# Reading, pooling and sparse attention of a streaming encoder block, planned as one stream

**Trace summary.** The page is one execution under the profiler, slowest core; times in us unless marked ns, Lnnn a source line. Parts: engine busy times, 40 slices in busy tenths (PEclk is TensorE's granted clock), DMA queues, the critical chain, the costliest instruction groups (busy, mean ns, idle before and its releaser), DMA issues.

```text
span 1353.8 us, 22587 instructions; the slowest of 8 cores (1338.6 to 1353.8 us)
## 1 busy us (share of the span) xinstructions
PE 1023.9 (76%) x6493; PEld 549.9 (41%) x6606; DVE 773.8 (57%) x1267; ACT 737.6 (54%) x1382; POOL 509.5 (38%) x860
## 2 busy tenths in 40 slices
PE   2986677788888899999887999989637778878100
PEld 1653233333333344444443444435326556666000
DVE  3656477788997897776531343435762233323595
ACT  4934567678877888888873222236313343332243
POOL 1047566555544545556741000002114343442122
PEclk9998678899998999999998999999857898988655
DMA  9603344466765698886796302036227999998795
GB/s 199 135 1 52 51 67 75 78 95 93 95 94 88 101 106 103 112 104 108 95 133 130 53 1 32 1 106 220 81 70 226 313 320 308 343 292 273 235 335 217
DMA packets 72142, 187.50 MB, mean 139 GB/s; under 512 B 16697, under 2 KB 28473, under 8 KB 65872
## 3 DMA queue, kind: packets, MB, share of 16 engines
q0 software_dynamic: 49136, 87.35, 39.8%
q1 hardware_dynamic: 18272, 86.05, 20.2%
q10 hardware_dynamic: 4608, 12.58, 2.3%
HBM read 222.93 MB, written 88.08 MB: 230 GB/s over the span
## 4 chain that ended last, share of the span: by engine, by line
PE 47%; DMA 14%; issue 12%; DVE 11%; POOL 8%; ACT 6%; POOLq 0%; ACTq 0%; DVEq 0%; SPq 0%
PE ps L1265 8%; DMA R<-u_rows,R 7%; DVE R L1192 4%; DMA R<-y_rows 4%; PE ps L1739 4%; PE ps L997 3%; PE ps L1046 3%; PE ps L1055 3%; PE ps L1054 3%; PE ps L1756 3%; PE ps L1044 3%; PE ps L1617 2%; DMA R<-w_in 2%; PE ps L1259 2%; PE ps L1254 2%
## 5 line engine op out<-in xcount | busy, mean ns | idle before, releaser
L1192 DVE TENSOR_SCALAR_CACHE_REDUCE R<-R 128x272 bf16<-128x272 f32 (+14 forms) x240 | 336.5, 1422 | 82.4 <-POOL R L952 80.9
L1114 ACT ACTIVATE R<-ps,R 128x512 bf16<-128x512 f32 x304 | 209.2, 691 | 58.6 <-PE ps L1046 47.9
L1085 ACT ACTIVATE R<-ps 128x400 bf16<-128x400 f32 (+14 forms) x352 | 158.2, 513 | 23.8 <-PE ps L985 22.5
L949 POOL TENSOR_SCALAR R<-R 128x1 f32<-128x1 f32 x240 | 78.6, 327 | 176.0 <-DVE R L1192 173.3
L997 PE MATMUL ps<-R 128*128 128x400 bf16 (+14 forms) x352 | 104.0, 372 | 49.4 <-POOL R L882 35.2
L1054 PE MATMUL ps<-R 128*128 128x512 bf16 x294 | 113.8, 387 | 21.0 <-ACT R L1122 20.8
L1046 PE MATMUL ps<-R 128*128 128x512 bf16 x304 | 118.0, 388 | 2.7 <-issue 0.9
L1055 PE MATMUL ps<-R 128*128 128x512 bf16 x300 | 115.9, 386 | 1.9 <-ACT R L1122 1.4
L1265 PE MATMUL ps<-R 128*128 128x512 bf16 x504 | 115.6, 380 | 0.5
L1853 DVE COPY R<-ps 128x512 f32<-128x512 f32 x64 | 44.2, 690 | 124.3 <-PE ps L1756 124.1
L1284 DVE TENSOR_TENSOR R<-R,ps 128x512 f32<-128x512 f32 x64 | 43.9, 688 | 119.3 <-ACT R L1274 87.1
(11 more groups left out here) (205 smaller groups left out, 1832.5 us busy)
## 6 DMA issues: line engine op xcount, KB each, us to landing
R<-expert_bf SPq DMA_DIRECT2D x32, 1024.0 KB, 11.0
R<-x SPq DMA_DIRECT2D x32, 512.0 KB, 6.6
expert_bf<-w_eg POOLq DMA_DIRECT2D x32, 512.0 KB, 7.0
expert_bf<-w_eu POOLq DMA_DIRECT2D x32, 512.0 KB, 6.7
expert_bf<-w_ed POOLq DMA_DIRECT2D x32, 512.0 KB, 6.5
R<-expert_bf SPq DMA_DIRECT2D x32, 512.0 KB, 12.0
R<-y_rows SPq DMA_DIRECT2D x16, 1024.0 KB, 29.3
out<-R ACTq DMA_DIRECT2D x16, 512.0 KB, 11.2
```

What stands on the lines that cost most here:

```text
L1085: act.activation(out=rbuf[RBUF_OF[key]][:, 0:c1 - c0], in_=banks[bank_of[key]][:, 0:c1 - c0], func=AF.Relu).then_inc(free_act.sem, 1)
L1114: act.activation(out=pT[g % 4], in_=banks[bank_of[s]][:, 0:512], func=AF.Exp, scale=ATTN_SCALE, bias=negsh[:, p % 2:p % 2 + 1]).then_inc(f ...
L1192: dve.tensor_scalar(out=junk2[p % 2][:, 0:S], in0=score3[p % 3][:, 0:S], scalar1=mids[:, n - 1:n], scalar2=None, op0=ALU.is_ge, op1=ALU.ad ...
```

**Old kernel.**

| what | us |
|---|---|
| time, median of 3 runs (range) | 1364.12 (1361.38 to 1368.37) |
| span of the profiled execution, slowest core | 1353.8 |
| spans of the 8 cores in it | 1338.6 to 1353.8 |
| TensorE busy in the first 700 us | 566.2 |
| ScalarE busy in the first 700 us | 513.9 |
| VectorE busy in the first 700 us | 494.2 |
| GpSimd busy in the first 700 us | 361.8 |
| TensorE busy in the whole span | 1023.9 |

**Computes.**

```python
u = _rmsnorm(h, norm1_g[l])
q, c, iq, ik, iw, pv, gates = jnp.split(u @ w_in[l], split_at, axis=-1)
c = _rmsnorm(c, kv_norm_g[l])                                       # 128 wide
q_abs = jnp.einsum('bthd,chd->bthc', q, w_uk[l])                    # 8 heads of 64 to 128
...
rel = jax.nn.relu(jnp.einsum('bqhd,bsd->bqhs', qi, ik))             # 8 index heads of 32
score = jnp.einsum('bqhs,bqh->bqs', rel, qw)
score = jnp.where(admissible[None], score, -jnp.inf)                # chunk-causal
_, sel = lax.top_k(score, k_top)                                    # 256 keys a query
logits = jnp.einsum('bqhc,bqkc->bqhk', qa, c_sel).astype(jnp.float32) * ATTN_SCALE
p = jax.nn.softmax(logits, axis=-1).astype(c.dtype)
o_lat = jnp.einsum('bqhk,bqkc->bqhc', p, c_sel)
o = jnp.einsum('bqhc,chd->bqhd', o_lat, w_uv)
...
mean = (csg[:, 1:] - lower) / jnp.minimum(pos, float(w))[None, :, None]   # windows 2, 4, 8, 16
outs.append(mean - vg[:, :, g])                                     # then times w_pool, pool_scale
```

**Patch.** The two stages become one list of steps. A small scheduler, run before compilation, gives every step an engine, an estimated duration, a rank, its needs and its PSUM banks, and orders the steps of each engine. Keys and values are projected per head once (64 wide), in place of absorbing each query tile and projecting each output tile. Queries are projected in blocks of 512 rows, stored to DRAM and loaded back per tile into a padded layout. An attention step takes eight heads: two mask products and four logit products into a pair of PSUM banks, one exponential over 1024 columns, then eight products in which the exponentials are the stationary operand and 65 columns move (64 values and a column of ones). The mask, with a bound of the logits added to it, goes into the product without being transposed. The softmax division is on VectorE. ReLU and scores take pairs of heads. The pooling's sliding means are products with banded matrices, of a high and a low bfloat16 part of the values. Counts 5 and 12 of the 16 run on ScalarE as sums of signs. The tile order is changed a little. Cut to its core:

```diff
--- before.py
+++ after.py
...
-ORDER = list(range(0, NT, 2)) + list(range(NT - 1, 0, -2))
-KEYS = [[16] + list(range(ORDER[p] + 1)) for p in range(NT)]
-STEPS = [(p, q, ci) for p in range(NT) for q in range(2) for ci in range(ORDER[p] + 2)]
-FIRST_STEP = {p: STEPS.index((p, 0, 0)) for p in range(NT)}
...
+ORDER = [0] + list(range(1, NT, 2)) + list(range(NT - 2, 0, -2))
...
+PAIR = {(0, 1): 0, (2, 3): 1}
+MISC, SUM, ACC = 6, 7, (4, 5)
+KT_CUTS = [(0, 128)] + [(128 + 512 * b, 640 + 512 * b) for b in range(4)]
...
+        add(('vmm', n), ('PE',), 1.73, rk + 4, [('ut', n)] + ([('vmm', n - 1)] if n else []), banks=many, at=arrive['slab'])
+        add(('vh', n), ('ACT',), 0.53, rk + 4, [('vmm', n)] + ([('pd', n - 2)] if n >= 3 else []))
+        add(('vd', n), ('DVE',), 0.63, rk + 4, [('vh', n)], frees=[('vmm', n)])
+        if n:
+            add(('pd', n), ('PE',), 0.7, rk + 6, [('vd', n), ('vd', n - 1)] + ([('pd', n - 1)] if n > 1 else []), banks=many,
+                at=arrive['more'])
+            add(('dt', n), BOTH, out_f, rk + 6, [('pd', n)] + ([('pp', n - 2)] if n > 2 else []), frees=[('pd', n)])
+            add(('pp', n), ('PE',), 0.23, rk + 6, [('dt', n), ('wp',)], banks=many)
+            add(('po', n), BOTH, out_f, rk + 6, [('pp', n)], frees=[('pp', n)])
+    add(('wk',), ('POOL',), 2.0, -300, at=arrive['mid'])
+    add(('wp',), ('POOL',), 1.3, -299, at=arrive['more'])
...
+            add(('sm', n), ('PE',), 0.1 + w * 0.00042, rs_, needs, banks=[(0, 1), (2, 3)])
+            needs = [('sm', n)] + ([('sr', n - 1)] if n else []) + ([('sd', n - 3)] if n >= 3 else [])
+            add(('sr', n), ('ACT',), 0.14 + 2 * w * 0.000833, rs_, needs, frees=[('sm', n)])
+            needs = [('sr', n), ('dg', p)] + ([('sd', n - 1)] if n else [])
+            add(('sd', n), ('PE',), 0.1 + 2 * w * 0.00042, rs_ - 1, needs, banks=[(7,)] if pair == 0 else None)
+            if pair == 3:
+                needs = [('sd', n)] + ([('fin', p - 3)] if p >= 3 else []) + ([('pad', 2)] if p == 2 else [])
+                add(('sc', p, ch), ('ACT',), 0.1 + w * 0.000833, rs_ - 1, needs, frees=[('sd', n - 3)])
+            item += 1
+        add(('init', p), ('DVE',), 0.2 + S * 0.00104, rc, [('sc', p, ch) for ch in range(len(chunks_of(j)))])
...
+            add(('lg', g), ('PE',), 0.87, ra, needs, banks=[(0, 1), (2, 3)])
+            needs = [('lg', g)] + ([('ex', g - 1)] if g else [('cr', 16), ('xn', 16), ('vmm', 16)]) + ([('vl', 'a', g - 3)] if g >= 3 else [])
+            add(('ex', g), ('ACT',), 0.98, ra, needs, frees=[('lg', g)])
+            needs = [('ex', g)] + ([('vl', 'a', g - 1)] if g else [('one',)] + [('vxe', i) for i in range(17)])
+            add(('vl', 'a', g), ('PE',), 0.27, ra - 80, needs, banks=[(4, 5)] if c == 0 else None)
+            g += 1
+        first = g - (j + 2)
...
+        add(('nm', p), ('DVE',), 0.95, ra - 60, [('vl', 'a', g - 1)] + ([('ot', p - 2)] if p >= 2 else []), frees=[('vl', 'a', first)])
+        add(('ot', p), ('PE',), 0.22, ra - 60, [('nm', p)], banks=one)
+        add(('oc', p), BOTH, out_h, ra - 60, [('ot', p)], frees=[('ot', p)])
+    for i in range(N_CONV):
...
+ACT_N = (5, 12)
+EARLY = -190
+SCORE_LEAD, SEARCH_LEAD = 60.0, 60.0
+GEN_RANK = -140
...
+                elif kind == 'sr':
+                    n = key[1]
+                    p, ch, c0, c1, pair = ITEMS[n]
+                    done(w, 'sm', n)
+                    if n >= 3:
+                        done(w, 'sd', n - 3)
+                    src = v3(doubles[BANKS_OF[('sm', n)][0] // 2][:, 0:1024], 512)
+                    act.activation(out=rbuf[n % 3][:, :, 0:c1 - c0], in_=src[:, :, 0:c1 - c0],
+                                   func=AF.Relu).then_inc(relu.sem, 1)
...
+                elif kind == 'ex':
+                    g = key[1]
+                    done(w, 'lg', g)
+                    if g == 0:
+                        done(w, 'vmm', 16)
+                    if g >= 3:
+                        done(w, 'vl', 'a', g - 3)
+                    act.activation(out=pT[g % 3], in_=v3(doubles[BANKS_OF[('lg', g)][0] // 2][:, 0:1024], 128), func=AF.Exp,
+                                   scale=ATTN_SCALE).then_inc(exped.sem, 1)
...
+                    act.activation(out=junk2[p % 2][:, 0:S], in_=score3[p % 3][:, PAD:PAD + S], func=AF.Sign, scale=-1.0,
+                                   bias=mids[:, n - 1:n], accum_out=cnts[:, n - 1:n]).then_inc(count_act.sem, 1)
...
+                    dve.tensor_scalar(out=mb2[p % 2][:, 0:PAD + S], in0=score3[p % 3][:, 0:PAD + S],
+                                      scalar1=mids[:, NIT:NIT + 1], scalar2=cq[:, p:p + 1],
+                                      op0=ALU.is_lt, op1=ALU.add).then_inc(found.sem, 1)
...
+                    dve.reciprocal(out=rcp.rearrange("p (a b) -> p a b", a=2),
+                                   in_=mk_ap(acc, 64, [[pstep(acc), 128], [512, 2], [65, 4]])).then_inc(divide.sem, 1)
...
+                    for hb in range(2):
+                        last = dve.tensor_tensor(out=v3(osb[p % 2][:, 256 * hb:256 * hb + 256], 64),
+                                                 in0=mk_ap(acc, 512 * hb, [[pstep(acc), 128], [65, 4], [1, 64]]),
+                                                 in1=mk_ap(rcp, 4 * hb, [[pstep(rcp), 128], [1, 4], [0, 64]]), op=ALU.mult)
...
+                    rows, c0 = (16, 576) if n == 1 else (128, 512)
+                    for g in range(4):
+                        o = banks[bk][:, 128 * g:128 * g + 128]
+                        for i, src in enumerate((vh[n % 3], vl[n % 3])):
+                            pe.matmul(o, lhsT=src[:, 128 * g:128 * g + 128], rhs=band[:, 128 * g:128 * g + 128],
+                                      start=(i == 0), stop=False)
+                        for i, src in enumerate((vh[(n - 1) % 3], vl[(n - 1) % 3])):
+                            last = pe.matmul(o[:, 0:16], lhsT=src[0:rows, 128 * g:128 * g + 128],
+                                             rhs=band[0:rows, c0 + 16 * g:c0 + 16 * g + 16], start=False, stop=(i == 1))
+                    last.then_inc(filled.sem, 1)
...
+                    rep = mk_ap(neg_id, 0, [[pstep(neg_id), 128], [0, 4], [1, 128]])
+                    for bk in (b0, b1):
+                        pe.matmul(banks[bk], lhsT=mb2[p % 2][:, 128 * c:128 * c + 128], rhs=rep, start=True, stop=False)
+                    for m in range(4):
+                        o = banks[(b0, b1)[m // 2]][:, 256 * (m % 2):256 * (m % 2) + 256]
+                        last = pe.matmul(o, lhsT=kT[:, m, 128 * c:128 * c + 128], rhs=qpad[p % 2][:, 2 * m:2 * m + 2, :],
+                                         start=False, stop=(m % 2 == 1))
+                    last.then_inc(filled.sem, 1)
...
+                    for h in range(8):
+                        o = banks[4 + h // 4][:, 65 * (h % 4):65 * (h % 4) + 65]
+                        last = pe.matmul(o, lhsT=pT[g % 3][:, h, :], rhs=vx[:, c, 65 * h:65 * h + 65],
+                                         start=(c == 0 and h % 4 == 0), stop=(c == last_c and h % 4 == 3))
+                    last.then_inc(value.sem, 1)
...
-                    mrow = mk_ap(mbT2[p % 2], i * 128, [[pstep(mbT2[p % 2]), 128], [0, 4], [1, 128]])
-                    pe.matmul(banks[bk][:, 0:512], lhsT=cnT[:, kc0:kc0 + 128], rhs=qabs2[p % 2][:, 4 * q:4 * q + 4, :],
-                              start=True, stop=False)
-                    pe.matmul(banks[bk][:, 0:512], lhsT=ident_bf, rhs=mrow, start=False, stop=True).then_inc(full.sem, 1)
...
-                    pe.matmul(banks[ACC_O][:, 0:512], lhsT=ckeys[:, KEYS[p][ci], :], rhs=pT[g % 4], start=first, stop=last)
-                    pe.matmul(banks[ACC_S][:, 0:512], lhsT=ones_bf, rhs=pT[g % 4], start=first,
-                              stop=last).then_inc(value.sem, 1)
...
-            pe_read(pe, w)
-            pe_attend(pe, w)
+            pe_front(pe, w)
...
```

More of the change, by code:

```diff
@@ L88, in chunks_of @@
     return [(c, min(c + w, S)) for c in range(0, S, w)]
-ORDER = list(range(0, NT, 2)) + list(range(NT - 1, 0, -2))
-KEYS = [[16] + list(range(ORDER[p] + 1)) for p in range(NT)]
-STEPS = [(p, q, ci) for p in range(NT) for q in range(2) for ci in range(ORDER[p] + 2)]
-FIRST_STEP = {p: STEPS.index((p, 0, 0)) for p in range(NT)}
+ORDER = [0] + list(range(1, NT, 2)) + list(range(NT - 2, 0, -2))
+PAD = 112
+W0 = T + PAD
 N_CONV = 3 * N_EXP
[L96 to L149, removed]
@@ L152, in score_items, with seen @@
+PAIR = {(0, 1): 0, (2, 3): 1}
+MISC, SUM, ACC = 6, 7, (4, 5)
+KT_CUTS = [(0, 128)] + [(128 + 512 * b, 640 + 512 * b) for b in range(4)]
+def seen(j):
+    return 16 + 128 * (j + 1)
 def score_items(p):
     return [(ch, c0, c1, pair) for ch, (c0, c1) in enumerate(chunks_of(ORDER[p])) for pair in range(4)]
[L156 to L160, removed]
@@ L163, in braid @@
[L163 to L208, removed]
-        else:
[L210 to L249, removed]
@@ new lines, with __init__, add, run @@
+class Planner:
```

(190 more changed lines are left out.)

1373 lines of the change are left out of this document (661 added, 712 removed).

**Estimate beforehand.** TensorE was taken to bound reading and attention: its work falls from about 575 to 520 us, taking about 600 at 87% busy, so the part ends 110 us sooner, the rest unchanged; forecast 1256 us, range 1195 to 1315.

**Outcome.** Slower: a run takes 0.59% more time than it did.

The changed kernel takes 1368.21 us (median of 20 runs) against 1361.03 us for the kernel before on the same chips: a ratio of 1.0059, 95% interval 1.0035 to 1.0083. It is a little slower, where a gain of about 8% was forecast. The profiled execution spans 1362.9 us, against 1353.8. Some executions, whatever the kernel, run at a lower granted clock on one die and take some per cent longer, so beside a median over all executions stands what the undisturbed ones took.

The account below looks back on a forecast made before the run.

Parts of the forecast that it names:

- The work of TensorE: Reading and attention: TensorE bounds this part, and its busy time falls from about 575 to 520 us.
- 280 us of attention products become 228: Attention on TensorE: 304 x 4 x 0.23 = 280 us now; afterwards 152 eight-head steps of 1.5 us, 228 us.
- 30 saved: TensorE: wide query products, and no absorbing, mask transposes or output projections, save some 30 us more.
- 35 added: TensorE: band products, head keys and values and the new bound add about 35 us.
- eight value products of a step: Attention on TensorE: the eight short products of an eight-head step, priced by their weight loads at 0.6 us.
- The work of ScalarE and VectorE: Reading and attention: both engines come down too and end near 460 us each.
- the paired ReLUs: ScalarE: taking ReLUs in pairs saves about 25 us.
- the counts moved: Two of sixteen counts go from VectorE to ScalarE: VectorE drops some 42 us, ScalarE gains about 40.
- With TensorE about 87% busy, 520 us take about 600: Reading and attention: the part takes about 600 us, ending 110 us sooner than near 710; the rest is unchanged.
- Scores and searches begin during the reading, so the weak first 200 us fill up: Reading: one list of steps lets scores and searches start early, filling the weak first 200 us.
- the pooling sums: Late in the reading, pooling sums hold everything up, with TensorE busy only 40.2 of 60 us; VectorE drops them.
- The way to the other side: Shared bank pairs and fixed order stall every engine: part 745 us, kernel 1400; slower by over 0.5% had chance 0.08.

**Why the prediction was wrong.**

**The main cause.** The forecast was 1256 us; measured were 1368.21. The change sends blocks of queries to DRAM and fetches them back tile by tile, and these transfers run beside the conversion of the expert weights. With the conversions in full, a 512 KB store took 21.9 us and a 64 KB load 9.7 us (medians of the first 300 us), against 2.7 and 2.5 us with nearly all conversions cut to a sixteenth. The reading waits for the stores, since their buffers are needed again (ScalarE stood 29.0 us for one). The bound of the logits, the mask and the logits of a tile all wait for its load, and so, in a fixed order, does what stands behind them. On the chain of waits the stores make up 44 us and the loads 81. With the round trip alone taken out (later tiles use the first tiles' queries) the kernel took 1309.29 us, a ratio of 0.9575 (0.9508 to 0.9642) to the kernel before in place of 1.0059: some 66 us. With the round trip kept and the conversions cut the ratio was 0.9641, with both edits 0.9516, so that the two take away largely the same loss. A gain of some 4% was there, and these waits ate it; what another way of bringing the queries to their tiles would cost is not in that figure.

The Trainium skill states (DMA: Bandwidth & Descriptors, section Queues, rings and completion order) that a DMA engine takes turns between the queues that have work for it, a whole packet at a time. No run here shows these turns one by one. What the traces show is that a small load lands no sooner than a conversion does: with the conversions begun at 230 us, and the engines 83 to 100% busy from 300 to 700 us, the 64 KB load landed after 15.7 us, as late as a 512 KB conversion (15.3), and after 2.5 us where the conversions were cut.

**The work of TensorE, right in the total.** The prediction had it fall from about 575 to 520 us; measured to the last exponential it fell from 579.7 to 520.3. That it came so near is in part luck: its own terms (280 us of attention products become 228, 30 saved, 35 added) give 528, not 520. Part by part it was less exact: eight value products of a step were priced at 0.6 us, and the group takes 65.2 us for 152 steps, 0.43 us each; the head score products grew from 104.0 to 116.6 us.

**The work of ScalarE and VectorE, near in the total.** About 460 us each were forecast; 443.6 and 445.6 were measured. For ScalarE the terms do not give it: 513.9 us busy in the first 700 before, less 30 to 40 and 25, plus 40, is about 490 to 500. Exponentials, ReLUs and counts together saved only 32 of the 84 us that ScalarE lost (527.7 to 443.6). Missing was the softmax division, three passes of 56 us in all on ScalarE before (18.0, 18.9 and 19.5), which the forecast added to VectorE and did not take off ScalarE. The exponentials saved 54 us (154.7 in place of 209.2) where 30 to 40 were said, the paired ReLUs 15 us in place of 25, and the counts moved as priced (VectorE 43 us less; ScalarE 38 us more).

**"With TensorE about 87% busy, 520 us take about 600": the step that failed.** The part took 736 us, with TensorE 71% busy (520.3 of 736.3). It had been 81% busy before (579.7 of 718.0), and nothing in the trace of the kernel before showed why a fuller order should follow; the forecast took it from the plan being one list. In that step the queries' way through DRAM stands at no price at all, though the diff shows it and the kernel before shows the DMA engines 53 to 90% busy, with conversions, from 200 to 600 us. It cost the 66 us above.

**"Scores and searches begin during the reading, so the weak first 200 us fill up": failed as well.** The first count on VectorE starts at 165.8 us, later than before (143.5), and attention at 266.6 us in place of 179.6. In the first 200 us VectorE is busy 72.0 us; it was 112.1 (some of that the pooling sums, which are gone), and TensorE 127.1 us; it was 135.7. The forecast also misread where the reading was held up: it put the pooling sums into 140 to 200 us, but the kernel before had its search running there, and its pooling additions are among the longest pieces of the chain from 88 to 121 us. With the conversions cut and the round trip out the first count comes at 157.3 us and attention starts at 226.9, still later than before. That is the rest of the miss, about 39 us: even then the part takes 657 us, not 600, and the kernel 1294.78 us, not 1256, with TensorE 78% busy (515.0 of 657.8). What sets those 657 us was not tried and stays open; the trace shows VectorE busy 84.5 and 89.9 us of the two hundreds from 300 to 500 us, so little room is left there, while the first 200 us stay weak (92.0 us).

**The way to the other side, half right.** The forecast's way to a slower kernel was a fixed order that stalls every engine when an estimate is off: 745 us for the part and 1400 for the kernel. The part did take 736, near that, but mainly by another cause, the transfers. The order did stall, by the estimates of transfers (3 us for a load, 6 us for a store). But setting these two alone to 14 and 25 us gave 1369.65 us, no gain, which speaks for a transfer on the path more than for the order; it does not clear the order, as the early loads then took 26.0 us. The two pairs of PSUM banks that scores and logits share, which it blamed first, were not tested apart.

**What to carry to other kernels.**

Ask of every new DMA what runs beside it: a small load that compute waits for costs what the bulk traffic of that moment makes it cost, here 2.5 us or 6 to 26 (medians of a stretch), and moving the bulk traffic to another time may only move the meeting (with the conversions begun at 230 us and set closer the kernel took some 50 us more than before). The conversions are not the only such traffic: with them cut, two loads still took 7.8 and 12.7 us beside the weights of the next stage. Compare runs over all cores: the slowest core alone put 77 us on the round trip, the median of the cores 59. Less busy time on every engine says nothing of the end while the chain has a new kind of link in it; look for such links in the diff first and price them. An edit that helps while something is late (all counts on VectorE in place of two in sixteen on ScalarE: some 25 us) may be worth nothing once that is gone, so take the largest wait out before judging the rest.

**What the runs showed of the hardware.**

TensorE's granted clock fell though it had less to do: 0.93 over the part before, 0.82 after, and 0.85 with the conversions cut and the round trip out; the engine was 81%, 71% and 78% busy. In the changed kernel it was granted 0.64 from 200 to 300 us, that is, a good part of the time at 1.2 and not 2.4 GHz; just before, from 140 to 200 us, it had 0.88 while it was busy 42.2 of 60 us, and from 200 to 240 us it was busy only 17.8 of 40. The mean of a score product over the heads (the same 352 of them, 400 columns most often) was 372 ns before and 431 after. What of the 657 us that the part took there is due to the clock was not isolated.
